# Head norms as one narrow sum and four one-row spreads, a new order of panels and stores: one layer of a gated-DeltaNet, GLA and MoE step

## The chip, the cores and the metric

One core of a Trainium2 chip runs the whole program. The metric is the device time in microseconds (us) of one execution; lower is better. The engines are named PE (TensorE), DVE (VectorE), ACT (ScalarE), POOL (GpSimd) and SP (SyncE, which here only issues DMAs).

## What is computed

One layer of a hybrid decoder for 256 prompt tokens and 8 sequences of 8 sample tokens, 320 tokens in all, in float32. Cut to what matters here:

```python
h = _rms(x, norm1_w)
(qkv_a, z_a, alpha_a, beta_a, q_b, k_b, v_b, g_b, gk_lr, gate_a, gate_b) = split(h @ w_in)
qkv_a = short_conv(qkv_a)                                 # causal, 4 taps, then silu
qa = _l2norm(q of qkv_a) * DK_A ** -0.5                   # 4 heads of 128
ka = _l2norm(k of qkv_a)                                  # x * rsqrt(sum(x * x) + 1e-6), per head
o_a, new_gdn = _gated_delta_rule(qa, ka, va, g, beta, s_gdn)
o_a = _gated_head_rms(o_a, z_a, gdn_norm_w)               # o * rsqrt(mean(o * o) + eps) * w * silu(z)
o_b, new_gla = _gla(qb, kb, vb, log_a, s_gla)
o_b = _gated_head_rms(o_b, g_b, gla_norm_w)
merged = sigmoid(gate_a) * (o_a @ w_up_a) + sigmoid(gate_b) * (o_b @ w_up_b)
x = x + merged @ w_o
x = x + _moe(_rms(x, norm2_w))                            # top 4 of 32 experts, 12 MB of weights each
```

The outputs are the new tokens and the new states, among them `new_gdn` of the 8 sample sequences (2 MB) and their `new_gla` (1 MB).

## The kernel before

Nothing schedules the program: each engine runs a list written out by hand, and semaphores tie the lists together. Activations are kept with the feature on the partition and the 320 tokens along the row, so a head is one tile of 128 x 320.

**PSUM.** The eight banks are handed out in one fixed order, `psum_order`: the name at place i gets bank i mod 8 (the last twenty, in `ROUTING`, have banks of their own). `take(name)` makes PE wait until the bank's last user has freed it. `full(engine, name)` waits for PE's result, and `freed(engine, name)` for its reading. Each `step` or `free` on DVE and ACT waits for its own result.

**Matmuls.** `fm` (L617) multiplies one 128-column block of a weight panel with all 320 tokens: 8 matmuls over the 1024 features (4 in the two up projections). The trace shows each float32 matmul as two records, so such a block reads x16.

**Panels.** The mixer's weights come as 26 panels of 1 MB in a ring of 5 slots (`panels`, L387). SP loads panel i when panel i - 5 has had its `last_use` (L452). Panels 6 and 7 are the columns of the b-branch's queries and keys (`qb`, `kb`); 18, 19, 22 and 23 are the two halves of `w_up_a` and `w_up_b`, and 14 to 17, 20, 21, 24 and 25 are the gates' columns.

**After the panels** SP loads `w_o` and then the expert weights as 2 MB pieces in a ring of eight (L461). Pieces 6 and 7 wait until all six state outputs are stored (`out_sem`), pieces 4 and 5 until the last product with `w_o` (`wo11`), and every later one until PE has used the piece before it in its place.

**Head norms.** For each of the 4 query and 4 key heads, and later for the 4 heads of the output (`on`), `norm_qk` (L661, L1007) multiplies the squares with a full 128 x 128 matrix of ones, which leaves the sum in all 128 partitions. ACT takes Ln and then Exp of each head's 128 x 320 result (`inv_roots`, L1283 and L1285), and DVE multiplies it in (`normalise`, L1652). ACT reloads its table between Ln and Exp, once for each group of four.

**Order on PE after the convolution:** the small projection `ab` (L652), the four query norms, its turn `abt` (L695) and `lr` (L698), `qb0`, `qb1`, the two gate blocks `gk` (L705), the four key norms, `kb0`, `kb1`, `z0` to `z2`, and the first GLA level (L722). `abt` reads `abT`, a copy that ACT makes of `ab`'s bank. On DVE the key heads are normalised after the third GLA level, and the GLA chain (L1662 and on) starts when ACT's `la_act` is there.

**Order at the end of the mixer:** for each of eight column blocks m the gates `ga`, `gb`, then `ub` (with `w_up_b`) and `ua` (with `w_up_a`). `sample_updates(h)` and `sample_states(h)` make the new sample states of head h on PE and DVE. POOL stores them and reloads x, one DMA behind the other, as soon as the last head of `gdn_s` is written (L562 to L573).

## Time and profile before

| | us |
|---|---|
| median of 3 runs | 1343.47 (1342.88 to 1344.48) |
| profiled execution, its own time | 1344.53 |
| its span, first to last instruction | 1342.8 |
| PE busy | 1270.3 (95%) |
| DVE, ACT, POOL busy | 434.4, 265.1, 33.2 |
| packets of SP's DMA queue, as a share of 16 engines | 79.8% |
| HBM read and written | 442.30 MB, 5.02 MB |

The profiled execution is 1.06 us above the median, within the spread of the runs. The page's second part cuts the span into 40 slices of 33.6 us: the first eleven or so are the mixer, the rest the experts. Busy shares are averages over both, so each stage has to be read by itself.

### The profile page before, as it was taken

The page shows a single profiled execution, that of the slowest core. Times are in us where ns is not written, and L with a number is a line of the kernel's source. Part 1 is how long each engine was busy: PE and PEld are TensorE (multiplying, and loading weights), DVE is VectorE, ACT ScalarE, POOL GpSimd, SP SyncE. Part 2 cuts the span into 40 slices and gives each one's busy share as a digit, 9 for nine tenths or more (in the row PEclk, how much of TensorE's full clock was granted, in tenths as well). Part 3 has the DMA queues.
Part 4 walks back from the last instruction along what each step waited for, and adds up shares of the span by engine and source line. Part 5 has one row for each costly group of instructions (what it writes and reads, how often), then busy time and mean ns, then how long its engine had stood idle before and what let it go on. Part 6 is the DMA issues. An engine that isn't in the chain of part 4 may idle for free.

```text
span 1342.8 us, 16404 instructions
## 1 busy us (share of the span) xinstructions
PE 1270.3 (95%) x6334; PEld 644.0 (48%) x6334; DVE 434.4 (32%) x813; ACT 265.1 (20%) x497; POOL 33.2 (2%) x76
## 2 busy tenths in 40 slices
PE   7999999997999999999999999999999999999996
PEld 6767687665554434434344343433434343343433
DVE  3535765570135122321232212123221212322123
ACT  3375442220031101111011110101111010111102
POOL 6000000010000000000000000000000000000000
PEclk9999999998999999999999999999999999999999
DMA  9622300247578999999999999999999999999993
GB/s 271 190 85 78 94 32 1 86 118 266 210 257 363 422 428 428 428 429 429 429 429 428 429 428 429 429 428 429 429 428 428 429 429 429 429 429 429 427 428 156
DMA packets 61885, 447.76 MB, mean 333 GB/s; under 512 B 7637, under 2 KB 30249, under 8 KB 37276
## 3 DMA queue, kind: packets, MB, share of 16 engines
q1 hardware_dynamic: 59836, 440.34, 79.8%
q0 software_dynamic: 2016, 6.99, 1.7%
q8 instruction: 20, 0.33, 0.1%
q14 instruction: 13, 0.11, 0.0%
HBM read 442.30 MB, written 5.02 MB: 333 GB/s over the span
## 4 chain that ended last, share of the span: by engine, by line
PE 66%; DMA 29%; DVE 3%; issue 1%; ACT 1%; DVEq 0%; SPq 0%; ACTq 0%
PE bank L670 31%; DMA ring<-in_w_gate_up_dram 28%; PE bank L617 15%; PE bank L1101 7%; PE bank L1032 2%; PE bank L1197 1%; DMA ring<-in_w_up_b_dram 1%; PE bank L684 1%; PE bank L889 1%; PE bank L901 1%; PE bank L897 1%; PE bank L1176 1%; PE bank L632 1%; DVE qkgb L2023 1%; PE bank L1169 1%
## 5 line engine op out<-in xcount | busy, mean ns | idle before, releaser
L670 PE MATMUL bank<-ring,zgb 128*64 128x512 f32 x2560 | 563.4, 594 | 42.5 <-DMA ring<-in_w_gate_up_dram 34.2
L670 PEld LDWEIGHTS bank<-ring,zgb 128*64 128x64 f32 x2560 | 180.2, 137 | 422.4 <-issue 339.2
L2014 DVE COPY zgb<-bank 128x512 f32<-128x512 f32 x32 | 22.1, 692 | 602.4 <-PE bank L670 602.4
L617 PE MATMUL bank<-hTb,ring 128*128 128x320 f32 x640 | 178.3, 437 | 1.1 <-DVE hTb L1609 0.8
L617 PEld LDWEIGHTS bank<-hTb,ring 128*128 128x128 f32 x640 | 121.4, 191 | 53.4 <-issue 5.4
L670 PE MATMUL bank<-ring,oABb 128*64 128x512 f32 x512 | 113.4, 595 | 0.0
L1539 ACT COPY zgb<-bank 128x512 f32<-128x512 f32 x32 | 18.8, 586 | 427.2 <-PE bank L670 427.2
L1101 PEld LDWEIGHTS bank<-oABb,h2b 128*128 128x128 f32 (+1 forms) x768 | 88.7, 196 | 13.0 <-issue 13.0
L1101 PE MATMUL bank<-oABb,h2b 128*128 128x128 f32 (+1 forms) x768 | 94.1, 284 | 0.0
L1549 ACT COPY hTb<-bank 64x512 f32<-64x512 f32 x64 | 37.1, 580 | 251.4 <-PE bank L670 250.3
L1176 PE MATMUL bank<-hTb 128*128 128x512 f32 x136 | 68.2, 606 | 0.0
L670 PEld LDWEIGHTS bank<-ring,oABb 128*64 128x64 f32 x512 | 35.3, 137 | 65.0 <-issue 64.0
L1987 DVE TENSOR_TENSOR xbuf<-xbuf,bank 128x512 f32<-128x512 f32 x85 | 58.4, 688 | 19.3 <-PE bank L670 9.9
L2023 DVE TENSOR_TENSOR qkgb<-bank,masks 128x512 f32<-128x512 f32 x64 | 44.3, 692 | 39.5 <-PE bank L1197 34.1
L1197 PEld LDWEIGHTS bank<-ident,zgb 128*128 128x128 f32 x256 | 37.8, 205 | 17.4 <-ACT zgb L1539 7.8
L617 PE MATMUL bank<-oABb,ring 128*128 128x320 f32 x128 | 38.0, 455 | 8.0 <-DMA ring<-in_w_up_b_dram 8.0
L1197 PE MATMUL bank<-ident,zgb 128*128 128x128 f32 x256 | 42.3, 288 | 0.0
L617 PEld LDWEIGHTS bank<-oABb,ring 128*128 128x128 f32 x128 | 25.3, 200 | 20.7 <-DMA ring<-in_w_up_b_dram 8.5
L1530 ACT COPY zgb<-bank 128x512 f32<-128x512 f32 x32 | 18.8, 587 | 77.1 <-PE bank L1101 77.1
L1176 PEld LDWEIGHTS bank<-hTb 128*128 128x128 f32 x136 | 22.3, 193 | 22.9 <-issue 22.9
L1032 PE MATMUL bank<-ring,h2b 128*128 128x512 f32 x64 | 28.8, 598 | 0.0
L1543 ACT ACTIVATE qkgb<-qkgb 128x512 f32<-128x512 f32 x32 | 20.2, 630 | 42.6 <-DVE qkgb L2025 42.1
(385 smaller groups left out, 851.2 us busy)
## 6 DMA issues: line engine op xcount, KB each, us to landing
ring<-in_w_gate_up_dram SPq DMA_DIRECT2D x128, 2048.0 KB, 30.5
ring<-in_w_down_dram SPq DMA_DIRECT2D x64, 2048.0 KB, 35.3
ring<-in_w_in_dram SPq DMA_DIRECT2D x22, 1024.0 KB, 5.5
ring<-in_w_o_dram SPq DMA_DIRECT2D x4, 1024.0 KB, 10.4
ring<-in_w_up_a_dram SPq DMA_DIRECT2D x2, 1024.0 KB, 5.0
ring<-in_w_up_b_dram SPq DMA_DIRECT2D x2, 1024.0 KB, 10.8
out_dram<-ring POOLq DMA_DIRECT2D x1, 2048.0 KB, 12.9
xbuf<-in_x_prompt_dram SPq DMA_DIRECT2D x2, 512.0 KB, 3.9
```

The source lines that it names most:

```text
L617: mm = pe.matmul(o[0:m, 0:TOK], w[:, k, c0:c0 + m], rhs[:, k, :], start=(k == 0), stop=(k == kk - 1))
L670: mm = pe.matmul(o[64 * f:64 * f + 64, 0:width], lhs, w[f] if isinstance(w, list) else w[:, width * f:width * f + width], start=start, sto ...
L1032: mm = pe.matmul(o[:, :], merged[:, s, k, :], wo_slot(k // 2)[:, c:c + 512], start=(k == 0), stop=(k == KD - 1))
L1101: mm = pe.matmul(o[:, k, :], lhs, rhs, start=(s == TILE_ORDER[0] and k == 0), stop=(s == TILE_ORDER[-1]), skip_group_check=True)
L1176: mm = pe.matmul(bank[SC[j]][:, :], GTs[:, TILE_0[s]:TILE_0[s] + 128], y_sl[:, 512 * f:512 * f + 512], start=True, stop=True)
L1197: mm = pe.transpose(bank[FMB[q]][:, 128 * j:128 * j + 128], pre[:, q, j:512:4], ident[:, :])
L1530: link(nc.scalar.copy(xTe[:, 4 * f:4 * f + 4, :], p3(bank[7 - f], 4, 128)), xg_done, done)
L1543: link(A(sbuf_[:, :, :, :], gbuf[:, :, :, :], ACT.Sigmoid, scale=ALPHA), sg_ready, n * 2 + (x + 1))
L1549: ins = nc.scalar.copy(y_sl[SLOTS * x:SLOTS * x + SLOTS, 512 * f:512 * f + 512], bank[DN[x]][64 * f:64 * f + 64, :])
L1987: link(TTo(v, v, bank[SC[j]][:, :], ALU.add), acc_done, n * 5 + i)
L2014: link(V.tensor_copy(pre[:, 1, :], bank[PRE[1]][:, :]), pre_done[1], n * 2 + (x + 1))
L2023: inner(TTo(dst[:, :, :, :], src, bias, ALU.add))
```

## The change

Four things are changed.

1. **Norms.** `square_sums` multiplies the squares of the four heads of a group with 32 columns of ones each. The four results go to the partitions 0, 32, 64 and 96 of one bank. ACT takes one Ln and one Exp of that bank (`roots`), and `spread_roots` brings row 32h of the result to 128 partitions with a matmul that contracts one row, into four banks `nb`. DVE multiplies from there. It is done for queries, keys and outputs; the fourth norm of this kind (`om`, L865) stays as it was.
2. **Order after the convolution.** Both sums come first, `qb0` stands ahead of `abt` and `lr`, and `qb1` behind them. On ACT both groups' roots now stand ahead of the copies of `qb0`, `lr` and `qb1`. On DVE the keys are normalised ahead of the GLA chain. In the loop over heads that prepares the delta rule, DVE does the products with `bB` first, for all heads.
3. **Panels.** `w_up_b` stands ahead of `w_up_a` in both halves, as PE uses them.
4. **Stores.** POOL waits for panel 23 before it stores the sample states and issues what stands behind that. `sample_updates(2)` and `sample_states(2)` move between `ub0` and `ua0`.

PE after the convolution, from `ab` to the first GLA level; before (L661 the norms, L695 `abt`, L698 `lr`, L617 blocks of panels, L705 `gk`, L722 the level):

```order
L652 MATMUL bank<-hTb,ring 32x320 x8
L661 MATMUL bank<-oABb,ones 128x320 x4
L695 MATMUL bank<-ring 128x8 x2
L695 MATMUL bank<-ring 64x8
L698 MATMUL bank<-ring 16x320
L617 MATMUL bank<-hTb,ring 128x320 x16
L705 MATMUL bank<-ring 128x320 x2
L661 MATMUL bank<-oABb,ones 128x320 x4
L617 MATMUL bank<-hTb,ring 128x320 x40
L722 MATMUL bank<-ring 128x128 x8
```

and now (L653 `ab`, L662 `square_sums`, L711 and L714 `abt` and `lr`, L670 `spread_roots`, L720 `gk`, L735 the level):

```order
L653 MATMUL bank<-hTb,ring 32x320 x8
L662 MATMUL bank<-oABb,ones 32x320 x8
L618 MATMUL bank<-hTb,ring 128x320 x8
L711 MATMUL bank<-ring 128x8 x2
L711 MATMUL bank<-ring 64x8
L714 MATMUL bank<-ring 16x320
L618 MATMUL bank<-hTb,ring 128x320 x8
L670 MATMUL bank<-oABb,ones 128x320 x4
L720 MATMUL bank<-ring 128x320 x2
L618 MATMUL bank<-hTb,ring 128x320 x16
L670 MATMUL bank<-oABb,ones 128x320 x4
L618 MATMUL bank<-hTb,ring 128x320 x24
```

One block of eight (`qb0`) has moved ahead of `abt`, and each four full norms have become four narrow sums and four spreads.

PE around the output norm, before (L987 and L994 are `sample_updates`, L1007 the norms; the block on `hTb` is `gb3`, those on `oABb` are `ub` and `ua`):

```order
L987 MATMUL bank<-ring,xbuf 128x512 x2
L994 MATMUL bank<-ring 64x512 x2
L1007 MATMUL bank<-ring,ones 128x320 x4
L617 MATMUL bank<-hTb,ring 128x320 x8
L987 MATMUL bank<-ring,xbuf 128x512 x2
L994 MATMUL bank<-ring 64x512 x2
L617 MATMUL bank<-oABb,ring 128x320 x16
```

and now:

```order
L1001 MATMUL bank<-ring,xbuf 128x512 x2
L1008 MATMUL bank<-ring 64x512 x2
L662 MATMUL bank<-ring,ones 32x320 x4
L618 MATMUL bank<-hTb,ring 128x320 x8
L670 MATMUL bank<-ring,ones 128x320 x4
L618 MATMUL bank<-oABb,ring 128x320 x4
L1001 MATMUL bank<-ring,xbuf 128x512 x2
L1008 MATMUL bank<-ring 64x512 x2
L618 MATMUL bank<-oABb,ring 128x320 x12
```

The second pair of `sample_updates` has moved behind the first four up matmuls (`ub0`), and the spreads stand behind `gb3`.

POOL's DMA queue near the end of the mixer, with what each row waits for, before (`pfree` is a freed bank; the 128x32x128 row stores `gdn_s`):

```order
L560 DMA out_dram<-ring 128x4x128 [waits pfree4]
L562 DMA out_dram<-ring 128x32x128 [waits pfree1]
L563 DMA xbuf<-in_x_prompt_dram 128x2x1024
L565 DMA xbuf<-in_x_sample_dram 64x512 x2
L568 DMA zgb<-in_b_down_dram 32x1024
L569 DMA h2b<-in_b_gate_up_dram 128x512
L570 DMA out_dram<-ring 128x2x128
L573 DMA out_dram<-ring 128x16x128 [waits pfree3]
```

and now (`wfull3` is the landing of panel 23):

```order
L560 DMA out_dram<-ring 128x4x128 [waits pfree6]
L563 DMA out_dram<-ring 128x32x128 [waits pfree4,wfull3]
L564 DMA xbuf<-in_x_prompt_dram 128x2x1024
L566 DMA xbuf<-in_x_sample_dram 64x512 x2
L569 DMA zgb<-in_b_down_dram 32x1024
L570 DMA h2b<-in_b_gate_up_dram 128x512
L571 DMA out_dram<-ring 128x2x128
L574 DMA out_dram<-ring 128x16x128 [waits pfree6]
```

The seven DMAs are the same; the first of them, and with it all that stand behind, now also waits for a panel. Three more names are in `psum_order`, so the banks of all later names are other ones; among the twenty with fixed banks, `wo2` (bank 2) used to follow `ub6` there and now follows `ua7`.

The diff's core:

```diff
-    o += ["ab"] + [f"nrm{t}" for t in range(4)] + ["abt", "lr", "qb0", "qb1", "gk0", "gk1"]
-    o += [f"nrm{t}" for t in range(4, 8)] + ["kb0", "kb1", "z0", "z1", "z2"]
+    o += ["ab", "nrm0", "nrm1", "qb0", "abt", "lr", "qb1"] + [f"nb{t}" for t in range(4)] + ["gk0", "gk1", "kb0", "kb1"]
+    o += [f"nb{t}" for t in range(4, 8)] + ["z0", "z1", "z2"]
...
-            ups = [w[0][:, 512 * f:512 * f + 512].rearrange("(k p) n -> p k n", p=128) for w in (w_up_a, w_up_b)]
+            ups = [w[0][:, 512 * f:512 * f + 512].rearrange("(k p) n -> p k n", p=128) for w in (w_up_b, w_up_a)]
...
-            ups = [f"ua{4 * f + 3}", f"ub{4 * f + 3}"]
+            ups = [f"ub{4 * f + 3}", f"ua{4 * f + 3}"]
...
             pool.dma_start(gdn_p[0, 0].rearrange("h d e -> d h e"), Sp[:, :, :]).then_inc(out_sem, 16)
+            pool.wait_ge(wfull[(P_M + 9) % MIX], 16 * ((P_M + 9) // MIX + 1))
             freed(pool, f"ss{HEADS - 1}1")
...
+            def square_sums(i, src, ready, first):
+
+                o = take(f"nrm{i}")
+                for h in range(HEADS):
+                    pe.wait_ge(ready, first + h + 1)
+                    mm = pe.matmul(o[32 * h:32 * h + 32, 0:TOK], ones[:, 0:32], src[:, h, :], start=True, stop=True)
+                done(mm, f"nrm{i}")
+
+            def spread_roots(i, src, ready):
+
+                pe.wait_ge(ready, i + 1)
+                for h in range(HEADS):
+                    o = take(f"nb{4 * i + h}")
+                    done(pe.matmul(o[:, 0:TOK], ones[32 * h:32 * h + 1, :], src[32 * h:32 * h + 1, :], start=True, stop=True),
+                         f"nb{4 * i + h}")
...
+            def roots(i, dst, width):
+
+                o = full(act, f"nrm{i}")
+                free(A(dst, o[:, 0:TOK], ACT.Ln, scale=1.0 / width, bias=eps[:, :]), f"nrm{i}")
+                step(A(dst, dst, ACT.Exp, scale=-0.5), nrm_ready)
...
-            inv_roots([f"nrm{t}" for t in range(4)], oA, 1.0, nrm_ready)
+            for i, dst in enumerate((oA, oB)):
+                roots(i, dst[:, 0, :], 1.0)
...
             for t in range(4):
                 normalise(t)
 
             step(V.memset(vTM[64:128, 2, :], 0.0))
             step(V.memset(ATg[64:128, 2, :, :], 0.0))
+            for t in range(4, 8):
+                normalise(t)
 
             dve.wait_ge(la_act, 1)
...
             for h in range(HEADS):
+                o = full(dve, f"bB{h}")
+                step(TTo(qkv[:, 8 + h, :], o[:, 0:TOK], qkv[:, 8 + h, :], ALU.mult))
+                free(TTo(oA[:, h, :], o[:, 0:TOK], qkv[:, 4 + h, :], ALU.mult), f"bB{h}")
+            for h in range(HEADS):
                 freed(dve, f"gB{h}")
...
                 free(TTo(gate_b[m % 4], o[:, 0:TOK], gate_b[m % 4], ALU.mult), f"ub{m}")
+                if m == 0:
+                    sample_states(2)
```

## Rows read from the trace of the kernel before

**Rows 1.** Page, part 2: rate of all DMAs in 40 slices of 33.6 us.
```profile
GB/s 271 190 85 78 94 32 1 86 118 266 210 257 363 422 428 428 428 429 429 429 429 428 429 428 429 429 428 429 429 428 428 429 429 429 429 429 429 427 428 156
```

**Rows 2.** Window of the expert stage: stretch, length, five engines, clock, DMA share, GB/s.
```profile
744.00:802.80 58.80, 55.03 (x275) 22.61 (x273) 14.21 (x25) 6.90 (x14) 0.00 (x0) 1.00 1.01 428
```

**Rows 3.** SP's timeline, expert loads: start, length, engine, line, count.
```profile
326.51 34.26 SPq L461 DMA_DIRECT2D ring<-in_w_gate_up_dram  x6
400.18 0.80 SPq L461 DMA_DIRECT2D ring<-in_w_down_dram  x2
```

**Rows 4.** Timeline from `ab` to the first level: PE and ACT.
```profile
67.64 1.28 PE L652 MATMUL bank<-hTb,ring 128*32 128x320 f32 x16
...
68.86 2.42 PE L661 MATMUL bank<-oABb,ones 128*128 128x320 f32 x8
...
72.81 1.28 ACT L1283 ACT_TABLE_LOAD   x1
...
72.89 0.79 PE L695 MATMUL bank<-ring 128*128 128x8 f32 x6 [1.61 <-issue]
...
74.10 2.21 ACT L1283 ACTIVATE oABb<-bank,eps 128x320 f32<-128x320 f32 x4
...
74.25 10.57 PE L617 MATMUL bank<-hTb,ring 128*128 128x320 f32 x32
...
77.62 1.98 ACT L1285 ACTIVATE oABb<-oABb 128x320 f32<-128x320 f32 x4
...
84.76 1.34 PE L705 MATMUL bank<-ring 16*128 16x320 f32 x4
...
88.28 21.70 PE L617 MATMUL bank<-hTb,ring 128*128 128x320 f32 x80
```

**Rows 5.** Windows, columns as rows 2: the clock after two waits of PE.
```profile
73.00:77.00 4.00, 4.00 (x14) 2.52 (x15) 0.67 (x4) 3.87 (x6) 0.00 (x0) 0.72 0.00 0
...
312.70:316.00 3.30, 3.30 (x7) 2.13 (x8) 0.00 (x0) 0.00 (x0) 0.00 (x0) 0.50 1.02 372
```

**Rows 6.** PE's timeline: matmuls on a part of the rows, two and eight at a time.
```profile
141.46 2.42 PE L820 MATMUL bank<-xbuf 4*128 4x320 f32 x16
...
152.89 1.09 PE L808 MATMUL bank<-ring 64*32 64x512 f32 x16 [0.27 <-issue]
```

**Rows 7.** Timeline, the GLA chain: its start on DVE, its operands, PE's first level.
```profile
90.55 0.82 DVE L1662 SCALAR_TENSOR_TENSOR ring<-qkgb,ring 128x640 f32<-128x640 f32 x1 [8.98 <-ACT ring L1336]
...
104.73 0.82 DVE L1689 SCALAR_TENSOR_TENSOR ring<-ring,qkgb 128x640 f32<-128x640 f32 x1 [8.13 <-ACT ring L1352]
...
109.91 1.65 PE L722 MATMUL bank<-ring 64*128 64x128 f32 x24
```

**Rows 8.** Timeline, PE's waits before the delta rule, and ACT's copies beside them.
```profile
150.63 1.13 PE L775 MATMUL bank<-ring,vTM 128*128 128x128 f32 x8 [1.27 <-DVE oABb L1758]
150.64 1.18 ACT L1412 COPY ring<-bank 128x256 f32<-128x256 f32 x3
```

**Rows 9.** Timeline, the output norm on PE and its use on DVE.
```profile
267.55 2.42 PE L1007 MATMUL bank<-ring,ones 128*128 128x320 f32 x8
...
273.82 0.49 DVE L1861 TENSOR_TENSOR oABb<-oABb,ring 128x320 f32<-128x320 f32 x1 [0.64 <-ACT ring L1285]
```

**Rows 10.** Timeline: POOL's first store, the panel of `w_up_b`, PE's wait for it.
```profile
290.72 1.72 POOL L562 DMA_DIRECT2D out_dram<-ring  x1 [28.99 <-DVE ring L1840]
...
296.05 0.37 SPq L452 DMA_DIRECT2D ring<-in_w_up_b_dram  x1
...
312.62 6.79 PE L617 MATMUL bank<-oABb,ring 128*128 128x320 f32 x16 [7.99 <-DMA ring<-in_w_up_b_dram]
319.25 8.78 PE L617 MATMUL bank<-hTb,ring 128*128 128x320 f32 x32
```

**Rows 11.** Page, part 6: DMA issues, KB each, median us from issue to landing.
```profile
ring<-in_w_in_dram SPq DMA_DIRECT2D x22, 1024.0 KB, 5.5
```

**Rows 12.** Timeline at the first product with `w_o`: PE, and DVE on `ua7`.
```profile
358.10 7.09 PE L670 MATMUL bank<-ring,h2b 128*64 128x512 f32 x32
358.28 0.49 DVE L1875 TENSOR_TENSOR qkgb<-bank,qkgb 128x320 f32<-128x320 f32 x1 [1.63 <-PE bank L617]
```

More of the change, by code:

```diff
@@ L95, in psum_order @@
     o += ["gb0", "o0", "s0", "ga1", "ks1", "rt2", "gb1", "rt1", "v2", "ga2", "v1"] + upd[0] + ["gb2", "o1", "s1", "o2", "ga3"]
-    o += upd[1] + [f"on{h}" for h in range(HEADS)] + ["gb3"] + upd[2]
+    o += upd[1] + ["nrm2", "gb3"] + [f"nb{t}" for t in range(8, 12)]
     for m in range(KD):
@@ L654, in _ @@
             done(mm, "ab")
-            def norm_qk(t):
-                pe.wait_ge(sq_ready, t + 1)
-                o = take(f"nrm{t}")
-                src = (oA if t < 4 else oB)[:, t % 4, :]
-                done(pe.matmul(o[:, 0:TOK], ones[:, :], src, start=True, stop=True), f"nrm{t}")
+            def square_sums(i, src, ready, first):
[10 more added lines that the diff above has]
+                         f"nb{4 * i + h}")
             def z(t):
@@ L686, in vb, with narrow @@
                 done(mm, f"vb{s}")
-            for t in range(4):
-                norm_qk(t)
+            for i, src in enumerate((oA, oB)):
+                square_sums(i, src, sq_ready, 4 * i)
+            def narrow(nm, p, t):
+                panel_in(p)
+                done(fm(f"{nm}{t}", p, 128 * t, hT), f"{nm}{t}")
+            narrow("qb", P_QB, 0)
             pe.wait_ge(consts, 3)
@@ L698, in _ @@
             done(pe.matmul(o[0:RANK, 0:TOK], sel4[:, 8:24], abT[:, :], start=True, stop=True), "lr")
-            panel_in(P_QB)
-            for t in range(2):
-                done(fm(f"qb{t}", P_QB, 128 * t, hT), f"qb{t}")
+            narrow("qb", P_QB, 1)
+            spread_roots(0, oA[:, 0, :], nrm_ready)
             freed(pe, "lr")
@@ L705, in _ @@
                 done(pe.matmul(o[:, 0:TOK], gk_up[:, 128 * t:128 * t + 128], lrT[:, :], start=True, stop=True), f"gk{t}")
-            for t in range(4, 8):
-                norm_qk(t)
-            panel_in(P_KB)
             for t in range(2):
-                done(fm(f"kb{t}", P_KB, 128 * t, hT), f"kb{t}")
+                narrow("kb", P_KB, t)
+            spread_roots(1, oB[:, 0, :], nrm_ready)
             for t in range(3):
@@ L848, in _ @@
             gla_states()
-            pe.wait_ge(qk_ready, 8)
+            for t in range(4, 8):
+                freed(pe, f"nb{t}")
             for s in range(3):
@@ L1003, in _ @@
             sample_updates(1)
-            for h in range(HEADS):
-                pe.wait_ge(osq_ready, HEADS + h + 1)
-                o = take(f"on{h}")
-                done(pe.matmul(o[:, 0:TOK], ones[:, :], osq[:, h, :], start=True, stop=True), f"on{h}")
+            square_sums(2, osq, osq_ready, HEADS)
             gate("gb", 3)
-            sample_updates(2)
+            spread_roots(2, osq[:, 0, :], nrm_ready)
             for m in range(KD):
@@ L1342, in _ @@
             step(A(hb[:, 4:8], hb[:, 4:8], ACT.Exp), ab_exp)
-            inv_roots([f"nrm{t}" for t in range(4, 8)], oB, 1.0, nrm_ready)
             for t in range(2):
@@ L1412, in _ @@
                 free(nc.scalar.copy(kdG[s][0:n, :], o[0:n, 0:256]), f"gT{s}")
-            act.wait_ge(qk_ready, 8)
+            for t in range(4, 8):
+                freed(act, f"nb{t}")
             gla_rows(0)
@@ L1462, in _ @@
             sigmoid_gate("ga", 3)
-            inv_roots([f"on{h}" for h in range(HEADS)], osq, DV, onr_ready)
+            roots(2, osq[:, 0, :], DV)
             sigmoid_gate("gb", 3)
@@ L1649, in normalise @@
             def normalise(t):
[L1650 to L1653 removed]
+                o = full(dve, f"nb{t}")
+                free(STT(out=qkv[:, t, :], in0=qkv[:, t, :], scalar=DK_A ** -0.5 if t < 4 else 1.0, in1=o[:, 0:TOK],
+                         op0=ALU.mult, op1=ALU.mult), f"nb{t}")
             for t in range(4):
@@ L1659, in _ @@
             step(V.memset(ATg[64:128, 2, :, :], 0.0))
+            for t in range(4, 8):
+                normalise(t)
             dve.wait_ge(la_act, 1)
@@ L1736, in _ @@
             differences([(0, PROMPT, 128, 127), (PROMPT, TOK - PROMPT, 8, 7)], False)
-            for t in range(4, 8):
-                normalise(t)
             attention(3)
```

28 lines of the change are left out of this document (12 added, 16 removed).

## The prediction

> **What bounds the kernel now.** I read the rates by slice first. From the fourteenth slice on, DMAs move 428 to 429 GB/s without a break [rows 1], and in a window of the expert stage PE is busy for 55.03 of 58.80 us beside a DMA share of 1.01 [rows 2]. So the experts' weights set the pace once they flow, and PE can neither gain nor lose there. What moves the end is when that flow begins. SP issues the first expert pieces behind the mixer's last panels [rows 3], each when PE has used what lies in its slot, and in the slices before the fourteenth the rates are lower and uneven, so the DMA engines still wait for PE. Hence the second reading: time saved on PE's path in the mixer moves the whole rest forward, one for one, provided that SP's queue moves with it. Third, the timeline of PE in the mixer, for what it waits for there. It is short: 1.61 us behind the convolution [rows 4], 1.27 and 0.27 us ahead of the delta rule [rows 8, 6], and 7.99 us for a panel [rows 10]. Twice the granted clock falls behind such a wait: means of 0.72 and 0.50 stand in the rows, so part or all of those windows ran at 1.2 in place of 2.4 GHz [rows 5]. All else is PE at work.
>
> **The change part by part.** Times are those of the profiled execution (1344.53 us, span 1342.8); a saving there is taken from the median of 1343.47. A warm block of eight matmuls costs (109.91 - 88.28) / 5 = 4.33 us [rows 4, 7], a half block of the up projections 2.17.
>
> *A, from `ab` to the first level (68.86 to 109.91).* Four full norms took 2.42 us once (68.86 to 71.28) and 2.25 the second time. A sum now takes 32 columns per head. `ab` has that form: 68.86 - 67.64 = 1.22 us for eight such matmuls [rows 4], so four cost 0.61. The spreads are not in the trace. Eight matmuls on four rows each, in two row groups by turns, took 2.42 us, 0.30 each, and eight that lay in eight parts of the array 1.09 together, although each streams 512 columns, not 320 [rows 6]. Four row groups side by side would then need 0.6 us; in pairs 1.2; one behind the other 2.4, as the full norms [rows 4]. I take 0.6, since the row of eight is the nearest in form; 2.4 stays for the range, and below 0.6 nothing is expected, since that is one matmul's own time.
> The Trainium skill, TensorE: Matmul & The Clock Gate, Part 3 (Measured speedup vs the span model), gives four row tiles a speedup of 3.07, not 4. By that figure and the 2.42 us of the full norms a spread is 0.79 us, an estimate, and the sum of this text would be smaller by up to 0.6 us over three groups. The trace has no such four tiles to decide it.
>
> Now the walk. Sums end at 68.86 + 2 x 0.61 = 70.08, `qb0` at 74.41; `abT` was copied by 72.8, when ACT's next table load begins [rows 4], so the 1.61 us are covered by `qb0` and the 1.85 us that the two blocks behind it lost at the lower clock (84.76 - 74.25 = 10.51 against 8.66) go with them. `abt` and `lr` (74.25 - 72.89 = 1.36) end at 75.77, `qb1` at 80.10. ACT from 72.81: load 1.28, Ln 0.55, load 1.28, Exp 0.50 gives the queries' roots at about 76.4 and the keys' at 80.1; then `qb0`'s scaling and the copy of `lr` (some 0.45 each, an Exp's 0.5 less a little for the smaller `lr`), so `lr` is free at 81.05. The spreads end at 80.70, `gk` waits 0.35 for `lr` and ends 1.27 later (86.03 - 84.76), at 82.32. `kb0` and `kb1` end at 90.98, the keys' spreads at 91.58, three `z` at 104.57. Against 109.91 that is **5.3 us** (4.5 with spreads in pairs, 2.2 one by one).
> DVE's new order could undo it: the four key products (0.49 each by the like product of rows 9, and a gap) now stand ahead of the GLA chain and wait for the keys' spreads, so the chain starts near 93.3, not 90.55 [rows 7]. Behind it are queued the decays, and ACT and PE wait for them. The chain's own DVE work is 104.73 - 8.13 - 90.55 = 6.05 us; of the 8.13 us wait, 6.74 were ACT's loads, Ln and Exp of the keys (1.28 + 2.21 + 1.28 + 1.97, sizes as in rows 4), which are gone. So operands are ready at 93.3 + 6.1 + 1.4 + 1.7 = 102.5, 2 us before PE asks. That is the cover; if the spreads came 3 us later, PE would wait 1.
>
> *B, ahead of the delta rule.* DVE did `bB` of head 2 so late that PE's GLA output waited 1.27 us for its bank [rows 8]. With `bB` first that bank is free early, but what follows needs the copies that ACT starts at 150.64 [rows 8], some 0.7 us after PE would ask. The 0.27 us wait [rows 6] goes too. Gain about **0.9 us**.
>
> *C, output norm.* 2.42 us [rows 9] become 0.61 and a spread of 0.6, but `ua0` waits for DVE, which starts on the outputs when its copies of h = 3 are done: 273.82 - 0.64 = 273.18 [rows 9], and needs some 4.5 us for eight products of half a us with their gaps. `ua0` then starts near 277.8, not 278.5: **0.7 us**; one by one it loses 0.7. ACT's pair of loads, Ln and Exp hides beside `gb3`.
>
> *D, the panel.* `w_up_b`'s second half was asked for at 296.05, when its slot came free, 5.3 us behind POOL's first store, and landed at 312.62 [rows 10]. An undisturbed panel takes 5.5 us [rows 11]. Now the slot is freed by `ub3`, 2.2 us earlier, no store is under way, and the panel (now `w_up_a`) is used a half block later: asked for at 293.9, landed at 299.4, needed at 304.63 + 2.17 = 306.8, in times of before. The wait of 7.99 us goes, and with it 319.25 - 312.62 - 4.33 = 2.30 us at the lower clock: **10.3 us**. POOL waits in its place; behind that wait lie the stores of the states, the reload of x and the experts' biases. They now start at 299.4 and meet panel 25, asked for behind `ga5` at 313.3 and needed for `gb6` at 326.3. Its cost lies between none (5.5 us to land) and a wait of 3.6 us (16.6, as `w_up_b` beside the stores). From the first store to that panel's landing it was 21.9 us; the same bytes from 299.4 on end at 321.3, so I take none, with 5 us to spare.
>
> *E, a new wait.* `wo2` now takes the bank of `ua7`, which DVE frees at 358.28 + 0.49; PE began at 358.10 [rows 12]. It costs **0.65 us**. The other banks' last users are done by then.
>
> Sum: 5.3 + 0.9 + 0.7 + 10.3 - 0.65 = 16.55 us, from 1343.47 to **1327 us** (1328 for a profiled execution). SP's queue hangs on PE, so the flow starts 16.5 us earlier and ends so.
>
> **Rivals.**
> *One by one.* If row groups do not overlap, A is 2.2 and C -0.7: 12.1 us, 1331.4. Against it speak rows 6.
> *The wait moves to panel 25.* If the stores, started 8.7 us later, hold panel 25 as they held `w_up_b`, PE waits 3.6 us at `gb6` and up to 2.3 at the lower clock: 1330.6 to 1333. For it speaks that SP's and POOL's transfers shared the engines in rows 10. The Trainium skill, DMA: Bandwidth & Descriptors (Queues, rings and completion order), says that an engine takes its queues by turns, packet by packet; by that rule the panel gets half the rate while stores are left, which the 16.6 us of rows 10 agree with.
> *It does not do what it says.* If panel 23 is slow for another reason than the stores (its rows are read beside panel 24), it lands 16.6 us after 293.9, at 310.5: a wait of 3.7 us, the stores later still, panel 25 in their middle: about 10 us gone, 1337.
> *Slower.* SP stands at the wait for the six stores with pieces 6, 7, 4 and 5 queued behind. It gets there behind `ua7`, near 342 now; the stores should be down at 315. Each us beyond 342 delays the flow by one once the idle time of slice 13 (5 us by rows 1) is used up. To end slower than before the stores would have to take 46 us longer than reckoned, three times as long; at 50 us more it would be 1347. Nothing in the trace points there.
>
> **How the numbers follow.** Forecast 0.70, one by one 0.12, panel 25 0.10, not what it says 0.05 (with 0.02 of it for a loss that eats the whole gain), slower 0.02, unforeseen 0.01. A measurement of this kernel can tell about 0.2%, 2.7 us. Faster 0.95, same 0.03, slower 0.02. Low end: the forecast less 3 us for the spread of runs and for waits that I kept (0.35, 0.65, 0.7). High end 1331.5, which takes in one by one and half of panel 25.
>
> **What would show it.** PE without a gap between `ab` and `gk`; four spreads within 0.6 to 0.8 us; the first level near 104.6; no wait at `ua4` and none at `gb6`; the clock at 1.00 in both windows; `wo2` 0.6 us behind `ua7`; the first expert matmul 16.5 us earlier. It is wrong if the first level comes late on DVE, if a wait of several us stands at a gate's panel, or if the flow starts early but the end does not follow.

## The result, and the profile after

The changed kernel takes 1332.31 us (median of four executions, 1330.48 to 1334.02) beside 1343.74 for the kernel before on the same chip (four, 1342.88 to 1344.48): a ratio of 0.9915, 95% interval 0.9898 to 0.9932, so 11.4 us less. The forecast was 16.5 less, and the median lies 0.8 above the high end of its range. A second set of executions, `after_again` below, gave 1331.45 and 0.9905 (0.9889 to 0.9920); the median of all eight is 1331.45. So the sign and the size class were right, and some 3 to 5 us are missing.

The profiled execution took 1330.48 us with a span of 1328.8, 14.0 less than that of before. Its page still shows the experts' weights at 427 to 430 GB/s from the fourteenth slice on, up to the last (GB/s by slice, as in [rows 1]):

```profile
GB/s 272 193 95 69 95 33 1 97 113 349 253 250 364 429 427 429 428 429 429 428 428 429 429 428 430 428 428 428 429 428 429 430 428 429 428 428 428 429 428 158
```

PE from `ab` to the first level, as a timeline (start, duration, line and operation, shapes, records, the wait ahead). L653 is `ab`, L662 the two sets of sums, L711 and L714 `abt` and `lr`, L670 the spreads, L720 `gk`, L735 the first level:

```profile
67.76 1.28 PE L653 MATMUL bank<-hTb,ring 128*32 128x320 f32 x16
68.86 1.26 PE L662 MATMUL bank<-oABb,ones 128*32 128x320 f32 x16
70.05 4.57 PE L618 MATMUL bank<-hTb,ring 128*128 128x320 f32 x16
74.46 0.72 PE L711 MATMUL bank<-ring 128*128 128x8 f32 x6
75.11 0.71 PE L714 MATMUL bank<-ring 128*16 128x320 f32 x2
75.75 4.57 PE L618 MATMUL bank<-hTb,ring 128*128 128x320 f32 x16
80.25 0.82 PE L670 MATMUL bank<-oABb,ones 1*128 1x320 f32 x8
81.12 1.34 PE L720 MATMUL bank<-ring 16*128 16x320 f32 x4
82.39 8.88 PE L618 MATMUL bank<-hTb,ring 128*128 128x320 f32 x32
91.20 0.82 PE L670 MATMUL bank<-oABb,ones 1*128 1x320 f32 x8
91.95 13.19 PE L618 MATMUL bank<-hTb,ring 128*128 128x320 f32 x48
105.07 1.65 PE L735 MATMUL bank<-ring 64*128 64x128 f32 x24
```

No wait is left here, and two neighbouring blocks take 8.88 us, the warm time. The first level starts at 105.07 in place of 109.91 [rows 7]. A set of four spreads costs 0.75 to 0.87 us, start to start.

The same timeline ahead of the delta rule. L833 are the eight row spreads of b's gate, four rows each; the L618 behind them is `out_gate(0)`, L806 `gla_out(0)`'s second part, L868 the first transposes of the delta rule:

```profile
133.01 3.67 PE L680 MATMUL bank<-ring,hTb 128*64 128x256 f32 x32
136.62 2.42 PE L833 MATMUL bank<-xbuf 4*128 4x320 f32 x16
139.59 6.23 PE L618 MATMUL bank<-hTb,ring 128*128 128x320 f32 x16 [0.55 <-ACT ring L1416]
...
148.09 1.13 PE L806 MATMUL bank<-vTM,ring 128*128 128x256 f32 x4 [0.72 <-ACT ring L1434]
...
150.18 1.53 PE L868 MATMUL bank<-ident,h2b 128*128 128x128 f32 x12
```

`out_gate(0)` takes 6.23 us where 4.54 is the warm time of such a block (`later_2` below). The windows (PE, PE's weight loads, DVE, ACT and POOL busy, granted clock, DMA share, GB/s) say why: the granted clock has means of 0.61 and 0.82 there, so part of both windows ran at 1.2 in place of 2.4 GHz. In finer windows the low stretch lies at 139.6 to 143.1. The trace of before has no low clock from 79 us to the wait for `w_up_b`.

```profile
136.00:139.00 3.00, 3.00 (x24) 1.61 (x20) 2.79 (x7) 1.78 (x5) 0.00 (x0) 1.00 0.35 80
139.00:142.00 3.00, 2.45 (x7) 1.65 (x6) 2.83 (x6) 2.76 (x8) 0.00 (x0) 0.61 1.08 371
142.00:145.00 3.00, 3.00 (x10) 2.05 (x10) 2.76 (x8) 2.12 (x6) 0.00 (x0) 0.82 0.80 251
```

PE at the output norm (L662 sums, L670 spreads, `ub0` at 269.74, the moved update, `ua0` at 274.35), then around the up projections, and `wo2` (L680):

```profile
262.80 1.07 PE L1008 MATMUL bank<-ring 32*64 32x512 f32 x4
263.81 0.75 PE L662 MATMUL bank<-ring,ones 128*32 128x320 f32 x8
264.48 4.57 PE L618 MATMUL bank<-hTb,ring 128*128 128x320 f32 x16
268.99 0.82 PE L670 MATMUL bank<-ring,ones 1*128 1x320 f32 x8
269.74 2.42 PE L618 MATMUL bank<-oABb,ring 128*128 128x320 f32 x8
...
274.35 6.73 PE L618 MATMUL bank<-oABb,ring 128*128 128x320 f32 x24
...
300.40 4.47 PE L618 MATMUL bank<-oABb,ring 128*128 128x320 f32 x16
304.71 8.78 PE L618 MATMUL bank<-hTb,ring 128*128 128x320 f32 x32
...
344.38 7.09 PE L680 MATMUL bank<-ring,h2b 128*64 128x512 f32 x32 [0.74 <-DVE qkgb L1899]
```

`ub4` and `ua4` stand in one row at 300.40: the wait of 7.99 us [rows 10] is gone. POOL's store now starts when panel 23, asked for at 289.8, has landed:

```profile
295.33 1.72 POOL L563 DMA_DIRECT2D out_dram<-ring  x1 [37.34 <-DMA ring<-in_w_up_a_dram]
```

SP reaches the first expert pieces 10.07 us and the first `w_down` 13.73 us before the times of [rows 3] (326.51 and 400.18 there):

```profile
316.44 29.81 SPq L461 DMA_DIRECT2D ring<-in_w_gate_up_dram  x6
386.45 0.80 SPq L461 DMA_DIRECT2D ring<-in_w_down_dram  x2
```

From `wo2` to the end it is 984.7 us before (1342.8 - 358.10) and 984.4 after. So the argument that time saved on PE in the mixer comes out at the end held, and the question is only what PE saved: 358.10 - 344.38 = 13.72 us by the traces, not 16.55. (The stretches of the table add up to 13.80; between them 0.08 is lost.)

| Stretch | forecast | by the two traces |
|---|---|---|
| A, `ab` to the first level | 5.3 | 4.84 |
| B, first level to the transposes of the delta rule | 0.9 | -1.10 (0.87 gained, 0.28 for a longer wait and 1.69 for the low clock at `out_gate(0)` lost) |
| C, output norm to `ua0` | 0.7 | 0.41 |
| D, panel 23 | 10.3 | 10.47 |
| E, `wo2` | -0.65 | -0.82 |

Three questions were left: whether D's cause was the one told, where B's low stretch comes from, and why some executions are 2 to 3 us longer than the profiled one.

### The profile page after: what moved, and what is told of

The parts are those of the page before. It is cut to its first block, busy times and chain, and to the rows that moved or that the text cites. A ratio compares the mean times of both kernels' runs of the same rounds, so it can differ in the third digit from the quotient of the medians.

```text
span 1328.8 us, 16425 instructions
## 1 busy us (share of the span) xinstructions
PE 1265.7 (95%) x6358; PEld 640.2 (48%) x6358; DVE 434.2 (33%) x813; ACT 256.1 (19%) x479; POOL 33.4 (3%) x76
## 4 chain that ended last, share of the span: by engine, by line
PE 66%; DMA 28%; DVE 3%; ACT 1%; issue 1%; DVEq 0%; SPq 0%; ACTq 0%
PE bank L680 31%; DMA ring<-in_w_gate_up_dram 28%; PE bank L618 15%; PE bank L1114 7%; PE bank L1045 2%; PE bank L1210 1%; PE bank L694 1%; PE bank L903 1%; PE bank L915 1%; PE bank L911 1%; PE bank L1189 1%; PE bank L633 1%; DVE qkgb L2047 1%; PE bank L1182 1%; PE bank L735 0%
## 5 line engine op out<-in xcount | busy, mean ns | idle before, releaser
L680 PE MATMUL bank<-ring,zgb 128*64 128x512 f32 x2560 | 563.5, 594 | 42.2 <-DMA ring<-in_w_gate_up_dram 33.9
L680 PEld LDWEIGHTS bank<-ring,zgb 128*64 128x64 f32 x2560 | 180.3, 137 | 422.1 <-issue 339.3
L618 PE MATMUL bank<-hTb,ring 128*128 128x320 f32 x640 | 179.0, 437 | 1.3 <-DVE hTb L1632 0.8
L618 PEld LDWEIGHTS bank<-hTb,ring 128*128 128x128 f32 x640 | 121.1, 192 | 54.9 <-issue 7.4
L680 PE MATMUL bank<-ring,oABb 128*64 128x512 f32 x512 | 113.4, 595 | 0.0
L680 PEld LDWEIGHTS bank<-ring,oABb 128*64 128x64 f32 x512 | 35.3, 137 | 65.0 <-issue 64.0
L2011 DVE TENSOR_TENSOR xbuf<-xbuf,bank 128x512 f32<-128x512 f32 x85 | 58.4, 687 | 19.3 <-PE bank L680 9.9
L618 PE MATMUL bank<-oABb,ring 128*128 128x320 f32 x128 | 35.9, 435 | 0.1
L618 PEld LDWEIGHTS bank<-oABb,ring 128*128 128x128 f32 x128 | 24.1, 190 | 11.9 <-issue 1.3
```

What stands on the lines that cost most here:

```text
L618: mm = pe.matmul(o[0:m, 0:TOK], w[:, k, c0:c0 + m], rhs[:, k, :], start=(k == 0), stop=(k == kk - 1))
L680: mm = pe.matmul(o[64 * f:64 * f + 64, 0:width], lhs, w[f] if isinstance(w, list) else w[:, width * f:width * f + width], start=start, sto ...
L2011: link(TTo(v, v, bank[SC[j]][:, :], ALU.add), acc_done, n * 5 + i)
```

## The experiments

They ran in four sets, each beside the kernel before (medians 1344.61, 1344.84, 1344.87 and 1344.63 us there). The "changed" kernel is the kernel after; a "low stretch" is a time in which the granted clock is 0.50, 1.2 GHz. The theories (1, 1b, 1c) are named in the expectations.

### The changed kernel again

> The changed kernel once more, for a second trace and more executions of it. Theory 1 (low clock): the profiled execution of the changed kernel, at 1330.48 us the shortest of its four, had one stretch of 3.41 us at 1.2 GHz in the mixer, at out_gate(0); the executions at 1333 to 1334 us had a second one somewhere, which costs some 1.7 us. Expected: a median of 1331 to 1333 us, and in a profiled execution that is longer than the first, one more stretch below full clock in the mixer. Rival (flow): the clock records are alike and the experts' weights arrive more slowly, so that the first use of w_down comes at the same 386.5 us and the distance from there to the end is 1 to 3 us longer.

1331.45 us median (1331.13 to 1331.87). The trace repeats the first to 0.1 us: first level at 104.98, `out_gate(0)` 6.22 us with its low stretch at 139.5 to 142.9, `wo2` at 344.3, span 1328.9. The low stretch is no accident of one execution. No longer execution was caught here; `both_again` and `out_norm_full` below caught two, and their 984.6 and 984.3 us from `wo2` to the end put out the rival of a slower flow.

### D: which half of it did the work

Both halves without the norms (`panels_stores`), POOL's wait alone (`stores_only`), the panels' order alone (`order_only`), and all but the two halves (`norms_only`). The edits to the kernel before: the order of `ups` (with `last_use` and the loop over the up blocks to match) is `order_only`, the added line alone is `stores_only`:

```diff
-            ups = [w[0][:, 512 * f:512 * f + 512].rearrange("(k p) n -> p k n", p=128) for w in (w_up_a, w_up_b)]
+            ups = [w[0][:, 512 * f:512 * f + 512].rearrange("(k p) n -> p k n", p=128) for w in (w_up_b, w_up_a)]
...
+            pool.wait_ge(wfull[(P_M + 9) % MIX], 16 * ((P_M + 9) // MIX + 1))
```

> The kernel before with the two up panels in the new order and POOL's wait ahead of the state stores, and with nothing of the norms, the narrow columns, bB or the moved sample work. The prediction's term D stands alone: the 7.99 us wait and 2.30 us of low clock go, so w_down is first used 10.3 us earlier than 400.18 and the time is 1333.2 us. Rival, that the gain of the panel is partly given back at panel 25 or by the later stores: 3 to 6 us less, 1336 to 1339 us, with a wait at gb6.

> The kernel before with nothing but POOL's wait ahead of the sample states' store, in the old order of the up panels. Theory (the stores held the panel): w_up_b is asked for near 296 as before, lands within 6 us, near 301.5, ahead of its use at 304.6; the wait of 7.99 us and the low clock behind it go, and the time is the same 10 us shorter as with both halves of that part, 1333.5 to 1335 us. Rival (the slot came too late): the panel lands late with the stores gone as well, and a wait of several us stays.

> The kernel before with nothing but the new order of the up panels; POOL stores the states as early as before. Theory (the stores held the panel): the panel, now w_up_a, is asked for 2.2 us earlier and used 2.2 us later, but still lands some 16.6 us after it was asked for, near 310.5; a wait of 3 to 4 us stays where 7.99 stood, and the time is 4 to 6 us shorter than before, 1338.5 to 1340.5 us. Rival (the slot came too late): no wait is left and the time is 10 us shorter, 1333.5 to 1335 us.

> The changed kernel with the old order of the up panels and without POOL's wait: norms, narrow columns, bB and the moved sample work alone. By the trace of the changed kernel these parts gain 4.84 (first level) + 0.86 (delta rule) + 0.41 (output norm) and lose about 1.76 (low clock at out_gate(0)) and 0.3 there and 0.82 at wo2, so some 3.3 us if the panel's wait is unchanged: 1340 us. The old wait should grow, not shrink: up_b's panel is asked for as its slot comes free, behind the same stores, which do not move with PE by as much; if the landing stays where it is in time, all of the gain is lost and the time is 1343. By the prediction's own terms (5.3 + 0.9 + 0.7 - 0.65) it is 1337.2 us.

| Kernel | median us | ratio to before (95%) | panel 23: asked, landed after | wait of PE |
|---|---|---|---|---|
| panels_stores | 1334.03 | 0.9922 (0.9909 to 0.9936) | 294.5, 5.0 | none |
| stores_only | 1334.35 | 0.9922 (0.9908 to 0.9936) | 296.2, 5.1 | none |
| order_only | 1339.68 | 0.9962 (0.9948 to 0.9975) | 294.1, 16.4 | 3.60 |
| norms_only | 1342.28 | 0.9982 (0.9973 to 0.9991) | 294.3, 16.5 | 7.95 |

In `order_only` the panel is asked for earlier and used later, as forecast, and still PE waits, with a low clock behind it (8 records in 4.08 us in place of 2.2):

```profile
310.62 4.08 PE L617 MATMUL bank<-oABb,ring 128*128 128x320 f32 x8 [3.60 <-DMA ring<-in_w_up_a_dram]
```

In `stores_only` the panel is asked for as late as before (296.24), but POOL holds its store back until it has landed:

```profile
301.66 1.72 POOL L563 DMA_DIRECT2D out_dram<-ring  x1 [39.75 <-DMA ring<-in_w_up_b_dram]
```

So what POOL's queue moves held the panel (the state stores and the loads between them; which of these DMAs counts was not separated), and POOL's wait alone is worth all of D: 10.5 us, as both halves together. The order of the panels alone takes 2.2 + 2.2 us off the wait and gives 5.2; beside POOL's wait it adds nothing that can be measured. `norms_only` keeps 7.95 us of wait, so its 2.3 us come from A, B, C and E; by the terms of the sum it should have been 6.3. That is where the missing time lies. (That the wait would grow, as its expectation had it, did not come true: the store moved forward with the rest, from 290.72 to 289.12.)

### A and C: one part undone at a time

`abt_early` puts the narrow matmuls `abt` and `lr` back ahead of `qb0` (and, left out of these lines, ACT's copy of `lr` ahead of its scaling of `qb0`):

```diff
-            narrow("qb", P_QB, 0)
             pe.wait_ge(consts, 3)
...
+            narrow("qb", P_QB, 0)
             narrow("qb", P_QB, 1)
```

> The changed kernel with the narrow matmuls abt and lr back ahead of qb0 (and ACT's copy of lr ahead of its scaling of qb0), so that PE stands again where it stood 1.61 us before. By the prediction the wait comes back with the low clock behind it: PE waits 1.6 to 1.8 us behind the sums, qb0 and qb1 lose 1.85 us more, and the time is 3.5 us longer than the changed kernel's, 1335 us. Theory 1b: the wait comes back and costs 1.7 us; a low stretch behind it comes in place of the one at out_gate(0), not on top of it, and the time is 1.7 us longer, 1333 us.

1335.02 us median (1331.80 to 1335.81), 3.6 over the changed kernel. The traced execution (1335.74) is one of the longer four. In it PE waits 2.89 us, not 1.7, since the sums side by side end sooner and ACT's copy comes no earlier, and `qb0` with `qb1` takes 10.57 us in place of 8.88:

```profile
69.12 1.26 PE L662 MATMUL bank<-oABb,ones 128*32 128x320 f32 x16
73.27 0.80 PE L710 MATMUL bank<-ring 128*128 128x8 f32 x6 [2.89 <-issue]
73.99 0.71 PE L713 MATMUL bank<-ring 128*16 128x320 f32 x2
74.63 10.57 PE L618 MATMUL bank<-hTb,ring 128*128 128x320 f32 x32
```

`out_gate(0)` takes 5.97 us here all the same. So in this execution the low stretch at `qb0` comes on top of the one at `out_gate(0)`, and does not take its place: theory 1b fell on that point. The prediction booked 1.85 us for the clock at `qb0`; undone, it costs 1.69. But it does not cost that each time. Two of the six executions took 1331.80 and 1332.04 us at a mean clock of 0.998, against 1334.85 to 1335.81 at 0.995 to 0.996 in the others, so they likely had neither low stretch, like the traced execution of `later_2` (below; 0.998, none in the mixer). And in `panels_stores`, with the order of before, the wait of 1.61 us has no low clock behind it:

```profile
73.51 0.80 PE L696 MATMUL bank<-ring 128*128 128x8 f32 x6 [1.61 <-issue]
...
74.88 8.88 PE L618 MATMUL bank<-hTb,ring 128*128 128x320 f32 x32
```

`out_norm_full` puts the output norm back (four full matmuls `on0` to `on3` ahead of `gb3`, Ln and Exp on all four, no spreads):

```diff
-            square_sums(2, osq, osq_ready, HEADS)
+            for h in range(HEADS):
+                pe.wait_ge(osq_ready, HEADS + h + 1)
+                o = take(f"on{h}")
+                done(pe.matmul(o[:, 0:TOK], ones[:, :], osq[:, h, :], start=True, stop=True), f"on{h}")
             gate("gb", 3)
-            spread_roots(2, osq[:, 0, :], nrm_ready)
```

> The changed kernel with the output norm as before: four full norms ahead of gb3, no sums side by side and no spreads; the sample work stays behind ub0. The banks behind it turn by one, so that wo2's wait of 0.74 us may go; the norm's part is read at the first up block. By the prediction's term C the norm gave 0.7 us: from the update ahead of the norm to the matmuls of ua0 it takes 0.7 us longer than in the changed kernel. By its trace (0.4 us of gain where DVE sets the time of ua0): 0.4 us. Time 1331 to 1332 us.

1333.14 us median (1330.63 to 1334.65), not apart from the changed kernel. From the update ahead of the norm to `ua0` it takes 277.19 - 265.31 = 11.88 us against 274.35 - 262.80 = 11.55: C is worth 0.33, the smaller reading. Its trace shows two things besides. `ab` starts at 70.35, 2.6 us late, with a low stretch at 15.7 to 19.2 us. And panel 25 is late: asked for at 312.0, landed 14.0 us after, behind stores that started at 300.69 (5.4 us later than in the changed kernel, where PE itself is only 2.8 us earlier), while the changed kernel's (309.2, 10.9 us) left 1.8 us to spare:

```profile
326.09 4.57 PE L618 MATMUL bank<-hTb,ring 128*128 128x320 f32 x16 [1.16 <-DMA ring<-in_w_in_dram]
```

### B: the wait ahead of out_gate(0), and E: wo2's bank

`out_gate(0)` takes the bank of the first row spread, gB0, and waits until that is free. `g0_early` puts the last row spread behind `out_gate(0)`; the banks move up by one, and PE need not wait there; `both_mended` and `both_again` (the same file twice) also give `wo2` another bank:

```diff
-    o += ["g0"] + [f"gT{s}" for s in range(3)] + ["ob00", "ob01", "gs0", "oi0", "oi1"] + [f"kT{s}" for s in range(3)]
+    o[-1:] = ["g0", "bB3"]
+    o += [f"gT{s}" for s in range(3)] + ["ob00", "ob01", "gs0", "oi0", "oi1"] + [f"kT{s}" for s in range(3)]
...
-ROUTING = [("wo2", 2), ("wo00", 3), ("hT2", 4), ("x2s", 5), ("wo01", 6), ("bgu", 7), ("lg2", 0), ("hT00", 2), ("hT01", 3),
+ROUTING = [("wo2", 3), ("wo00", 2), ("hT2", 4), ("x2s", 5), ("wo01", 6), ("bgu", 7), ("lg2", 0), ("hT00", 2), ("hT01", 3),
```

> The changed kernel with the last one-row spread of b's gate (bB3) moved from ahead of out_gate(0) to behind it, so that out_gate(0) need not wait 0.55 us for gB0's bank. Theory 1: it is the wait that lets the clock fall; without it out_gate(0) takes 4.4 us and not 6.2, and the kernel is 1.8 to 2.3 us faster than the changed one. Rival: what PE does ahead of it (64 columns, four rows) lets the clock fall with or without the wait; then out_gate(0) still shows 6.2 us, and the time differs by 0.5 us at most.

> The changed kernel with the last row spread behind out_gate(0), as in the run before, and with the banks of the first two output tiles exchanged, so that wo2 takes a bank that DVE freed long before. Theory: no wait of 0.74 us is left at wo2, wo2 starts a bank's wait and its restart, 0.8 us, earlier behind ua7, and the time is 0.8 us below that of the kernel with the row spread alone: 1330 us. Rival: PE waits as long one tile later, for the same copy, and nothing is gained.

> The kernel with both mends (the last row spread behind out_gate(0), the banks of the first two output tiles exchanged) once more. Theory 1b: out_gate(0), for which PE waits for nothing here, takes 6.3 us again in one execution and 4.6 in another; from ab to wo2 it is 275.9 us with that low stretch and 274.2 without. The median lies between 1330 and 1332 us.

Medians 1330.86, 1332.18 and 1332.47 us; against the changed kernel's 1331.45 none can be told apart, so the 1.8 to 2.3 us expected of `g0_early` and the 0.8 more of `both_mended` were not seen. In the trace of `g0_early` `out_gate(0)` takes 4.57 us and the mixer has no low stretch. That was what theory 1 expected, but the missing wait alone does not do it: in `both_mended`, with the same instructions up to `wo2`, the clock falls with no wait at all, some 1.3 us into the block:

```profile
136.83 2.42 PE L833 MATMUL bank<-xbuf 4*128 4x320 f32 x14
139.18 6.27 PE L619 MATMUL bank<-hTb,ring 128*128 128x320 f32 x16
```

So the wait of 0.55 us is not needed for it, and theory 1 fell. The bank's part did what was expected: no wait at `wo2`, and from the spreads of the output norm to `wo2` 343.91 - 269.33 = 74.58 us against 75.39, so E costs 0.81. That is below what the medians can show.

`both_again` caught one of the longer executions (1333.67 us). Its first block of the convolution stage takes 6.13 us:

```profile
16.02 6.13 PE L619 MATMUL bank<-hTb,ring 128*128 128x320 f32 x16 [0.79 <-DVE hTb L1638]
```

The same block in `both_mended` (1330.36 us):

```profile
15.07 4.55 PE L619 MATMUL bank<-hTb,ring 128*128 128x320 f32 x16 [0.78 <-DVE hTb L1638]
```

`ab` starts at 70.50 in the one and at 67.97 in the other. The low stretch at 15.8 to 19.3 us and the slower start around it are the 2.5 us between the two at `ab`. The spans end 2.3 us apart (1331.0 and 1328.7), the times 3.3: the last 1.0 us lies outside what the trace covers.

### When PE gets there

`later_1` and `later_2` issue the eight matmuls of `ab` two and three times, in the changed kernel; `before_later_2` three times, in the kernel before. `g0_between` puts `out_gate(0)` into the middle of the row spreads and gives `wo2` the other bank. `before_again` is the kernel before once more.

```diff
-            for j in range(2):
+            for j in (0, 1) * 3:
```

> The changed kernel with the eight matmuls of ab issued twice, so that PE reaches all that follows 1.1 us later and nothing else is changed. Theory 1b (where the clock falls depends on when PE gets to a stretch of thin or short matmuls, not on one wait): the low stretch at out_gate(0) moves, goes or gets company, and the time is 1.1 us longer, give or take the 1.7 us of a stretch. Rival (the 0.55 us wait ahead of out_gate(0) makes the clock fall): the wait is unchanged, out_gate(0) takes 6.2 us again, no other stretch appears, and the time is 1.1 us longer.

> The changed kernel with the eight matmuls of ab issued three times, so that PE reaches all that follows 2.2 us later; the wait of 0.55 us ahead of out_gate(0) stays. Theory 1c (the time at which PE gets to the thin stretch decides): at out_gate(0) there is no low stretch, from there to wo2 it is 1.7 us shorter than in the changed kernel, and the time is 0.5 us longer than the changed kernel's, 1332 us. Rival (wait and thin matmuls decide): out_gate(0) takes 6 us again and the time is 2.2 us longer, 1333.6 us.

> The kernel before with the eight matmuls of ab issued three times: 2.2 us later behind that, nothing else. Theory 1c: the low stretch at qb0 goes or moves, and one comes at out_gate(0), where five traces of that program order show none; the time is 0.3 to 3.9 us longer than before. Rival (wait and thin matmuls decide): the low stretch stays at qb0, where the wait of 1.61 us stands, out_gate(0) takes 4.54 us, and the time is 2.2 us longer.

> The changed kernel with out_gate(0) put in the middle of the eight row spreads (behind gB2) and with the banks of the first two output tiles exchanged. The thin stretch ahead of out_gate(0) is 1 us shorter and has no wait behind it; the last three spreads come behind it. Theory 1c: the low stretch comes or not as the time falls, and the time lies between 1329 and 1332.5 us. Rival (wait and thin matmuls decide): out_gate(0) takes 4.5 us, there is no low stretch, and the time is 1329 us.

> The kernel before once more, for a second trace. Theory 1b (low stretches of 3.41 us come behind thin or short matmuls, one per execution on the average, and not at one place): one short low stretch besides the long one behind the wait for w_up_b, near 75 us or elsewhere in the mixer; the first level 40.6 us behind ab if it lies elsewhere, 42.3 if it lies there. Rival (the wait of 1.61 us makes it): always at 75 us.

Medians: `later_1` 1331.55, `later_2` 1330.97, `before_later_2` 1345.20 (ratio to before 1.0000, 0.9991 to 1.0009), `g0_between` 1332.79, `before_again` 1344.44. In `later_2` PE does 2.2 us of useless work and the time does not rise (`wo2` at 344.46, against 344.38). The same thin matmuls and the same wait stand ahead of `out_gate(0)`, and it is warm:

```profile
134.71 3.67 PE L680 MATMUL bank<-ring,hTb 128*64 128x256 f32 x32
138.31 2.42 PE L833 MATMUL bank<-xbuf 4*128 4x320 f32 x16
141.28 4.54 PE L618 MATMUL bank<-hTb,ring 128*128 128x320 f32 x16 [0.55 <-ACT ring L1416]
```

The mean clocks bear that out: 0.998 in three of its four executions, the traced one among them, and 0.997 or 0.996 in all eight of the changed kernel. In `before_later_2` the same matmuls and the wait of 0.27 us, behind which the five other traces with the order of before show 4.54 us, have the low clock behind them:

```profile
142.86 2.42 PE L820 MATMUL bank<-xbuf 4*128 4x320 f32 x16
145.56 6.22 PE L617 MATMUL bank<-hTb,ring 128*128 128x320 f32 x16 [0.27 <-ACT ring L1394]
```

This trace is a weaker test: it also has a low stretch at 15.8 us, `ab` started 2.8 us late for it, and `out_gate(0)` comes 1.4 us later than before. At `qb0` that kernel tells nothing, since the later `ab` also took the wait of 1.61 us away. `g0_between` has a warm `out_gate(0)` (4.57 us), but ACT's work on the gate moved with it, and in a new wait of 2.27 us the clock falls later, from 146.5 to 153.4 us:

```profile
147.37 2.05 PE L787 MATMUL bank<-ring,vTM 128*128 128x128 f32 x8 [2.27 <-ACT zgb L1419]
```

`out_gate(0)` and the short low stretches in all seventeen traces:

| Trace | starts at | wait ahead | takes | low stretch elsewhere in the mixer |
|---|---|---|---|---|
| before, before_again, stores_only, order_only | 144.1 to 144.4 | 0.27 | 4.54 | each at `qb0`, starting at 74.8 to 75.2 |
| panels_stores | 144.78 | 0.27 | 4.54 | 113.4 |
| before_later_2 | 145.56 | 0.27 | 6.22 | 15.8 |
| after, after_again | 139.59, 139.51 | 0.55 | 6.23, 6.22 | none |
| later_1 | 140.51 | 0.55 | 5.97 | none |
| norms_only | 142.15 | 0.55 | 6.00 | 83.6 |
| out_norm_full | 142.18 | 0.55 | 6.15 | 15.7 |
| abt_early | 144.14 | 0.55 | 5.97 | 75.3 |
| later_2 | 141.28 | 0.55 | 4.54 | none |
| g0_early | 139.70 | none | 4.57 | none |
| both_mended, both_again | 139.18, 141.71 | none | 6.27, 6.26 | none; 15.8 |
| g0_between | 138.45 | none | 4.57 | 146.5, twice as long |

(The low clock behind the wait for a panel, near 306 to 317 us, is left out.) Each of the short ones lasts 3.4 us and costs 1.4 to 1.7. The same instructions with the same wait are warm in one trace and not in another, and a shift by 2.2 us alone turned it in the changed kernel (`later_2`). So neither the instructions nor the wait decide alone. Theory 1c, that the time decides at which PE gets there, fits that best and is not shown: most kernels have one trace, and the time from the start of the trace does not do it by itself (`abt_early` is low at 144.14, the kernel before warm at 144.16). That the thin matmuls make a low stretch possible is argued from where it stands; no run left them out. The Trainium skill, TensorE: Matmul & The Clock Gate, Part 1, has the clock gate judge the engine on a count of its own that does not start with the kernel; that fits `g0_early` and `both_mended`, which differ by 0.5 us and come out both ways. It does not say why `after` and `after_again`, and `before` and `before_again`, have their low stretch at the same time to 0.2 us, and what the count starts from no run here shows.

## Why the prediction was right or wrong

**What bounds the kernel:** right. In the traces the end follows `wo2` by 984.3 to 985.4 us, whatever came ahead of it.

**D, 10.3 us:** right in cause and size (10.47 in the trace, 10.5 to 10.6 in `stores_only` and `panels_stores`). Of the two reasons that it named, stores out of the way and panels in another order, the first is enough. The rival "it does not do what it says" is out, but its reckoning, 3.7 us of wait for a panel that is asked for at 293.9 and still takes 16.6 us, is what `order_only` shows (3.60).

**A, 5.3 us:** 4.84. The walk through the order, ACT's pace and DVE's cover held, and so did the clock at `qb0` in the traces: undone, that part gave 3.6 us back in the median, though only 0.4 to 0.6 in two of six executions. Mis-sized was the spread, taken as 0.6 us from the eight matmuls of [rows 6]; two sets cost 0.87 and 0.75, 0.4 us more. The seven blocks took 0.5 more than at 4.33 us each, and 0.35 of that came back: the wait for `lr` stayed out. The rival "one by one" (2.4 us a set) is out. The Trainium skill, TensorE: Matmul & The Clock Gate, Part 3, with its speedup of 3.07 for four row tiles, came to 0.79 as an estimate, and the trace agrees.

**B, 0.9 us: the step that failed.** The waits named there went as reckoned (0.87). But the prediction put all else between the first level and the delta rule at nothing, without a reason. It looked for a low clock only in the two windows of [rows 5], and there the clock was at 1.00, as it wrote; that a low stretch could come where the trace of before had none was no term of it and no rival. In the changed kernel the row spreads, 4.8 us earlier, and `out_gate(0)` run into one: 1.69 us. Of the nine traces that have the changed head, and neither the shift of `later_2` nor the order of `g0_between`, eight show it there, and of the six with the order of before one. Why it comes there stays open (see above). Beside it the wait for gB0's bank grew from 0.27 to 0.55. Together that is 2.0 of the 2.8 us between sum and trace; most of the rest is A, C and E.

**C, 0.7 us:** 0.41 in the trace, 0.33 in `out_norm_full`; **E, -0.65:** -0.82, and 0.81 by `both_mended`. Both were right in kind and 0.2 to 0.3 too hopeful. In C the spread's price is part of it again; in E the restart behind the wait.

**Panel 25:** no wait, as forecast, but 1.8 us to spare and not 5 (asked for at 309.2, landed at 320.1, needed at 321.9). `out_norm_full` shows that the rival is near: stores 5.4 us later, and PE waits 1.16. What the prediction read out of the 16.6 us of [rows 10] for it does not hold: half the rate would make 11 us of 5.5, not 16.6.

**From the trace to the median:** the forecast took a saving in one execution off the median of the others. The two longer executions of the first set (1333.43 and 1334.02 us, mean clock 0.996 against 0.997 in the shorter two) were not traced; that they had a second low stretch, as `both_again` with 1333.67 us and 0.996 had, is likely and not shown. The allowance of 3 us for the spread of runs was put at the low end of the range; low stretches that come and go called for it at the high end.

No version here can be told to be faster than the changed kernel: `g0_early` (1330.86) and `later_2` (1330.97) lie within 0.6 us of it.

## What to carry to other kernels

When a load that PE needs is three times as slow as usual, look for the stores and loads of other queues that run beside it: holding them back by one wait on the other queue gave 10.5 us here without moving any work of PE. Price a new form of matmul by a row of the same form or by two ends that are far apart, since every set repeats the error. And when a change moves PE's work by some us, allow for a low stretch of clock more or fewer behind each wait or run of thin matmuls (on few rows or for few columns): here 1.4 to 1.7 us each, on both sides of the forecast.
